# The gated-delta phase of a decoder layer: the next tile's head placed inside the levels of the current tile

## The diff under test

The head of tile t + 1 is cut into pieces that stand inside the levels of tile t: query products of tile t itself in level 0, decay rows in level 1, the output transposes of tile t - 1 in level 2, key products in level 3, mask transposes in level 4, the first inverse in level 5. On TensorE a piece stands between the two Y halves of a level. Within a level all X products come ahead of the XT products, with a semaphore of their own, and the last level has no X products. MT and XT have two buffers, and OSQ and SD share the space of NW. Two gate halves are computed ahead of the first tile, one in each tile's tail after VN's products, and two at the end. The upper half of NW is written by ScalarE. The loops of the levels are written out. Of the diff, most removed lines and renamed operands are left out here.

```diff
...
-        E, MT, QK, X, XT, Y = (sb(n, [P, H, P]) for n in ("E", "MT", "QK", "X", "XT", "Y"))
-        MS = [sb(f"MS{i}", [P, H, P]) for i in range(2)]
+        E, MS0, Y, X, QK = (sb(n, [P, H, P]) for n in ("E", "MF", "Y", "X", "QK"))
+        MT, XT, MS = ([sb(f"{n}{i}", [P, H, P]) for i in range(2)] for n in ("MT", "XT", "MS"))
...
-        OS, VP = (lambda o: quarter(4 if o else 7)), (lambda o: quarter(5 if o else 6))
-        filler = GateFiller(nc, g, x, "gdn", G_PREP, G_GDN, 6)
+        OS, VP = (lambda o: quarter(3 if o else 7)), (lambda o: quarter(2 if o else 6))
+        KKB = lambda t: two(6 if t else 4)
+        filler = GateFiller(nc, g, x, "gdn", G_PREP, G_GDN, 0)
...
+            def decay_rows(t):
+                for h in range(H):
+                    row = t * H + h
+                    ins = nc.tensor.matmul(two(6)[:, slot(h), :], g.ident[0:NT * H, row:row + 1].to_broadcast([NT * H, P]),
+                                           g.GCT[:, :], start=True, stop=True)
+                ins.then_inc(s["gcb_done"], 1)
+            def key_products(dst, t, src0, done):
+                cols = slice(t * P, (t + 1) * P)
+                for h in range(H):
+                    c, r = h // 2, HD * (h % 2)
+                    ins = nc.tensor.matmul(dst[:, slot(h), :], g.PT[r:r + HD, CG + 4 + c, cols],
+                                           g.PT[r:r + HD, src0 + c, cols], start=True, stop=True)
+                ins.then_inc(s[done], 1)
+            def mask_transposes(t):
+                pe.wait_ge(s["ms0_ready"], t + 1)
+                for h in range(H):
+                    ins = nc.tensor.transpose(two(6)[:, h, :], MS0[:, h, :], g.ident[:, :])
+                ins.then_inc(s["ms0_transposed"], 1)
+            def out_transposes(t):
                 pe.wait_ge(s["on_ready"], t + 1)
+                if t + 1 < NT:
+                    pe.wait_ge(s["diff_ready" if t + 2 < NT else "qk_ready"], min(t + 3, NT))
                 for c in range(4):
                     ins = nc.tensor.transpose(g.PS[:, 7, c * P:(c + 1) * P], O[:, c * P:(c + 1) * P], g.ident[:, :])
                 ins.then_inc(s["ot_done"], 1)
...
+            def between(t, l):
+                if l == 0:
+                    if t:
+                        pe.wait_ge(s["vn_ready"], 2 * t)
+                        pe.wait_ge(s["os_used"], t)
+                    else:
+                        pe.wait_ge(s["x0_ready"], 2)
+                    key_products(two(6), t, CG, "qk_done")
+                if l == 1 and t + 1 < NT:
+                    pe.wait_ge(s["qk_ready"], t + 1)
+                    decay_rows(t + 1)
+                if l == 2 and t:
+                    out_transposes(t - 1)
+                if l == 3 and t + 1 < NT:
+                    pe.wait_ge(s["diff_ready"], t + 2)
+                    if t:
+                        pe.wait_ge(s["ot_copied"], t)
+                    key_products(KKB(t + 1), t + 1, CG + 4, "kk_done")
+                if l == 4 and t + 1 < NT:
+                    mask_transposes(t + 1)
+            def state_scores(t):
                 if t:
                     pe.wait_ge(s["ot_copied"], t)
-                filler.products(pe, 1)
-                pe.wait_ge(s["ms0_ready"], t + 1)
+                    pe.wait_ge(s["s_ready"], 2 * t)
+                if t + 1 < NT:
+                    pe.wait_ge(s["x0_ready"], 2 * (t + 2))
                 for h in range(H):
-                    ins = nc.tensor.transpose(two(0)[:, h, :], MS[1][:, h, :], g.ident[:, :])
-                ins.then_inc(s["ms0_transposed"], 1)
-                with pe.Fori(0, LV // 2) as i:
-                    for p in range(2):
-                        pe.wait_ge(s["ms_ready"], i * 2 + (t * LV + p + 1))
+                    c, r = h // 2, HD * (h % 2)
+                    ins = nc.tensor.matmul(OS(h % 2)[:, c, :], g.PT[r:r + HD, CG + c, t * P:(t + 1) * P], g.S[r:r + HD, c, :],
+                                           start=True, stop=True)
+                ins.then_inc(s["os_done"], 1)
+            decay_rows(0)
+            key_products(KKB(0), 0, CG + 4, "kk_done")
+            filler.products(pe, 2)
+            mask_transposes(0)
+            for t in range(NT):
+                XTt = XT[t % 2]
+                for l in range(LV):
+                    M = MS[l % 2]
+                    pe.wait_ge(s["ms_ready"], LV * t + l + 1)
+                    for a in range(2):
+                        if l:
+                            pe.wait_ge(s["x_ready"], x_count(t, l - 1, a))
+                        else:
+                            pe.wait_ge(s["x0_ready"], 2 * t + a + 1)
+                            pe.wait_ge(filler.copied, filler.u)
+                        for h in range(4 * a, 4 * a + 4):
+                            ins = nc.tensor.matmul(two(0)[:, h, :], M[:, h, :], X[:, h, :], start=True, stop=True)
+                        ins.then_inc(s["y_done"], 1)
+                        if a == 0:
+                            between(t, l)
+                    if l == 0 and t:
+                        pe.wait_ge(s["os_used"], t)
+                        pe.wait_ge(s["s_ready"], 2 * t)
+                        pe.wait_ge(s["o_ready"], 2 * t - 1)
+                    if l < LV - 1:
...
+                            if l:
+                                pe.wait_ge(s["xt_ready"], n_count(t, l - 1, a))
+                            pe.wait_ge(s["y_copied"], n_count(t, l, a))
...
+                                ins = nc.tensor.matmul(two(2)[:, h, :], XTt[:, h, :], Y[:, h, :], start=True, stop=True)
                             ins.then_inc(s["xy_done"], 1)
+                    for a in range(2):
+                        if l == LV - 1:
+                            pe.wait_ge(s["xt_ready"], n_count(t, l - 1, a))
+                            pe.wait_ge(s["y_copied"], n_count(t, l, a))
+                        for h in range(4 * a, 4 * a + 4):
+                            ins = nc.tensor.matmul(two(4)[:, h, :], Y[:, h, :], XTt[:, h, :], start=True, stop=True)
+                        ins.then_inc(s["yx_done"], 1)
+                state_scores(t)
...
-                if t:
-                    pe.wait_ge(s["s_ready"], 2 * t)
-                    pe.wait_ge(s["ot_copied"], t)
-                pe.wait_ge(s["qk_masked"], t + 1)
...
-                pe.wait_ge(s["w_copied"], 2 * t + 2)
+                pe.wait_ge(s["nw_low_ready"], t + 1)
+                pe.wait_ge(s["nw_high_ready"], t + 1)
...
+                filler.products(pe, 1)
                 pe.wait_ge(s["vn_ready"], 2 * t + 2)
                 pe.wait_ge(s["kx_ready"], 2 * t + 2)
...
+                pe.wait_ge(s["qk_masked"], t + 1)
...
                 ins.then_inc(s["ov_done"], 1)
-            transposes(NT - 1)
+            filler.products(pe, 1)
+            out_transposes(NT - 1)
+            filler.products(pe, 1)
...
+            def key_matrix(t):
                 dve.wait_ge(s["decay_ready"], t + 1)
-                dve.wait_ge(s["kkqk_done"], t + 1)
+                dve.wait_ge(s["kk_done"], t + 1)
                 for sl in range(H):
                     h = head_of(sl)
...
+                nc.vector.tensor_tensor(MS0[:, :, :], MT[t % 2][:, :, :], mask_bc(g.LM[:, 0, :]), ALU.mult).then_inc(s["ms0_ready"], 1)
+            def query_matrix(t):
+                dve.wait_ge(s["qk_done"], t + 1)
+                nc.vector.tensor_tensor(QK[:, :, :], two(6), E[:, :, :], ALU.mult).then_inc(s["qk_ready"], 1)
+            def first_transpose(t):
                 dve.wait_ge(s["ms0_ready"], t + 1)
-                nc.vector.tensor_tensor(XT[:, :, :], mask_bc(g.ident[:, :]), MS[1][:, :, :], ALU.subtract).then_inc(s["ms0_used"], 1)
+                nc.vector.tensor_tensor(XT[t % 2][:, :, :], mask_bc(g.ident[:, :]), MS0[:, :, :], ALU.subtract)
+            def first_inverse(t):
                 dve.wait_ge(s["ms0_transposed"], t + 1)
+                if t:
+                    dve.wait_ge(s["y_done"], n_count(t - 1, LV - 1, 1))
                 for a in range(2):
                     q = slice(4 * a, 4 * a + 4)
-                    nc.vector.tensor_tensor(X[:, q, :], mask_bc(g.ident[:, :], 4), two(0)[:, q, :], ALU.subtract).then_inc(s["x_ready"], 1)
-                with dve.Fori(0, LV // 2) as i:
-                    for p in range(2):
+                    nc.vector.tensor_tensor(X[:, q, :], mask_bc(g.ident[:, :], 4), two(6)[:, q, :], ALU.subtract).then_inc(s["x0_ready"], 1)
...
+            def out_rows(t):
+                dve.wait_ge(s["ot_done"], t + 1)
+                nc.vector.scalar_tensor_tensor(out=g.OT[:, 4:8, t * P:(t + 1) * P], in0=g.PS[:, 7, :].rearrange("p (c i) -> p c i", c=4),
+                                               scalar=g.nw_col[:, 0:1], in1=g.PT[:, CZ:CZ + 4, t * P:(t + 1) * P],
+                                               op0=ALU.mult, op1=ALU.mult).then_inc(s["ot_copied"], 1)
+            def between(t, l):
+                if l == 0:
```

(171 more changed lines are left out.)

26 lines of the change are left out of this document (5 added, 21 removed).

## The computation

```python
kk = jnp.einsum('nbhid,nbhjd->nbhij', kc * bc, kc) * decay
a_mat = jnp.eye(C) + jnp.where(strict, kk, 0.0)
sol = lax.linalg.triangular_solve(a_mat, rhs, left_side=True, lower=True, unit_diagonal=True)
u, w = sol[..., :Dv], sol[..., Dv:]
qk = jnp.where(tril, jnp.einsum('nbhid,nbhjd->nbhij', qc, kc) * decay, 0.0)
def step(S, inp):
    u_i, w_i, qk_i, qd_i, kt_i, gl_i = inp
    v_new = u_i - jnp.einsum('bhcd,bhde->bhce', w_i, S)
    o = jnp.einsum('bhcd,bhde->bhce', qd_i, S) + jnp.einsum('bhij,bhje->bhie', qk_i, v_new)
    S = S * gl_i[..., None, None] + jnp.einsum('bhcd,bhce->bhde', kt_i, v_new)
    return S, o
```

## Where the time went without the edit

| | before |
|---|---|
| median of three runs | 1943.72 us |
| profiled execution, its own time | 1943.77 us |
| its span in the trace | 1942.2 us |
| TensorE busy over the span | 1772.5 us (91%) |
| VectorE busy | 652.4 us (34%) |
| ScalarE busy | 306.3 us (16%) |
| GpSimd busy | 417.7 us (22%) |
| first and last TensorE work of the phase | 563.92 us and 836.0 us |

### Its profile

How to read it: one execution, slowest core, us unless ns; L and a number is a source line. 1 busy time by engine, 2 the same in 40 slices (tenths; PEclk the granted TensorE clock), 3 DMA queues, 4 the chain that set the end, 5 groups by cost and what they waited for, 6 DMA issues and landing times. The chain is left out here.

```text
span 1942.2 us, 25784 instructions
## 1 busy us (share of the span) xinstructions
PE 1772.5 (91%) x10004; PEld 1354.2 (70%) x10004; DVE 652.4 (34%) x1106; ACT 306.3 (16%) x580; POOL 417.7 (22%) x570
## 2 busy tenths in 40 slices
PE   7999998885899889869999898999999999999958
PEld 6887764553778888858785354778777877787733
DVE  1470003345534444527133365312221222122206
ACT  0010000442331111121300101111111111111111
POOL 3100000110012322300000003444444444444200
PEclk8999999797999979979999988999999999999979
DMA  6577422001110000033321171799999999999737
GB/s 209 188 228 217 152 83 102 1 0 44 44 44 1 0 1 1 0 94 89 130 87 65 63 312 61 286 362 353 369 363 373 361 359 355 361 356 358 297 126 315
DMA packets 104695, 350.08 MB, mean 180 GB/s; under 512 B 17029, under 2 KB 37565, under 8 KB 85420
## 3 DMA queue, kind: packets, MB, share of 16 engines
q1 hardware_dynamic: 84180, 300.32, 42.6%
q0 software_dynamic: 20448, 48.85, 7.2%
HBM read 331.39 MB, written 34.05 MB: 188 GB/s over the span
## 5 line engine op out<-in xcount | busy, mean ns | idle before, releaser
L2032 PE MATMUL PS<-w_gu,moe_xt 128*96 128x128 f32 x2048 | 383.9, 274 | 0.0
L2031 PE MATMUL PS<-moe_xt,w_gu 128*128 128x96 f32 x1920 | 348.3, 263 | 3.5 <-DVE moe_xt L2143 3.5
L2031 PEld LDWEIGHTS PS<-moe_xt,w_gu 128*128 128x128 f32 x1920 | 291.1, 192 | 21.5 <-issue 21.5
L2032 PEld LDWEIGHTS PS<-w_gu,moe_xt 128*96 128x96 f32 x2048 | 254.8, 165 | 0.0
L351 PE MATMUL PS<-XT,in_w 128*128 128x260 f32 x1024 | 230.9, 387 | 8.5 <-DMA in_w<-in_w_in 8.5
L2043 PE MATMUL PS<-w_d,moe_ht 128*96 128x512 f32 x512 | 230.4, 593 | 0.4 <-issue 0.4
L351 PEld LDWEIGHTS PS<-XT,in_w 128*128 128x128 f32 x1024 | 195.4, 192 | 42.8 <-DMA in_w<-in_w_in 8.7
L1950 POOL DMA_INDIRECT rows<-scratch_h,gather_index x180 | 183.9, 1022 | 89.6 <-POOL gather_index L1943 51.3
L2043 PEld LDWEIGHTS PS<-w_d,moe_ht 128*96 128x96 f32 x512 | 78.6, 164 | 103.1 <-issue 103.1
L2149 DVE TENSOR_TENSOR moe_h<-moe_sg,PS 96x128 f32<-96x128 f32 x64 | 18.1, 283 | 347.5 <-ACT moe_sgt L2097 347.5
L1955 POOL DMA_INDIRECT scratch_expert_rows<-moe_y,moe_scol x64 | 61.0, 953 | 295.9 <-DVE moe_xt L2143 168.1
(11 more groups left out here) (431 smaller groups left out, 2029.3 us busy)
## 6 DMA issues: line engine op xcount, KB each, us to landing
w_gu<-in_w_exp_gate SPq DMA_DIRECT2D x64, 1024.0 KB
w_gu<-in_w_exp_up SPq DMA_DIRECT2D x64, 1024.0 KB
w_d<-in_w_exp_down SPq DMA_DIRECT2D x64, 1024.0 KB, 6.8
in_w<-in_w_in SPq DMA_DIRECT2D x16, 1024.0 KB, 6.5
fin_row<-scratch_expert_rows SPq DMA_DIRECT2D x16, 1024.0 KB, 20.2
OT<-in_cache_sb_k SPq DMA_DIRECT2D x24, 256.0 KB, 3.6
OT<-in_cache_sb_v SPq DMA_DIRECT2D x24, 256.0 KB, 2.9
VT<-in_w_in POOLq DMA_DIRECT2D x5, 1024.0 KB, 6.4
```

Of the source, the lines that this page charges most:

```text
L2031: nc.tensor.matmul(col_major, WG[w][:, j, k, P:2 * P], xt[b][:, k, :], start=first, stop=False)
L2032: nc.tensor.matmul(row_major, xt[b][:, k, :], WG[w][:, j, k, 0:P], start=False, stop=False)
```

## Forecast, written ahead of the run

TensorE was taken to bound the phase, at 68.5 us a tile; of at most 56 us gain, 8 us were kept back, so 48 us came off 1943.7, giving 1896 us, range 1884 to 1917.

## Measured

Faster: a run takes 2.4% less time than it did.

The changed kernel takes 1894.9 us (median of four runs, 1892.38 to 1897.89) against 1942.18 us before: the ratio is 0.9757, with a 95% interval from 0.9739 to 0.9776, so 47.3 us less by the medians. The profiled execution's span is 1890.7 us against 1942.2.

What follows compares the result with a forecast made beforehand.

Steps and rivals of the forecast that it cites:

- the place of the heads: Between tiles: tiles 1 to 3 lose the bare head, its products lying between products of the tile before; no separate size.
- A wait of about 0.5 us at each level: At each level's start on TensorE: X products first give VectorE two groups' time, so the 0.5 us wait should go.
- No last X: In each tile's last level: the change takes out two groups of products, 1.8 us.
- The later tiles lose 16 us each: In the phase's tiles behind the first: each could fall by 16 us.
- the first about 10: In the phase's first tile: it could fall by about 10 us, since its head stays.
- the end costs 2 to 3: Behind the last tile: two gate halves cost 2 to 3 us.
- At most 56 us: Over the whole phase: the gain of all tiles less the cost at the end is at most 56 us.
- 8 kept back: Over the whole phase: 8 us held back for late handoffs and VectorE slowed beside the denser GpSimd work.
- The granted clock: On TensorE in a tile: 14 us are waits and stretches at a granted clock of 0.80 to 0.82.
- The way to slower: At the 24 written-out levels: code-loading waits of 2.4 us each would return 58 us, about 1953 us; slower had chance 0.05.

## Looking back

### Why the prediction was right

I had forecast 1896 us and 48 us less; measured were 1894.9 us and 47.3 us. The mechanism was the forecast one; that the sum fits so closely is in part luck, because two wrong terms cancel.

**The main cause is the place of the heads.** Before, TensorE stood idle for 4.3 us in the second tile's head and ran the first Y products at half pace (3.78 us; 2.05 at a clock of 1.00) while the decays, key matrix, mask and first inverse were made; now this chain runs beside the levels of the tile before. With the heads alone put back behind the tails the phase is 254.4 us long against 222.9, 31.6 us more, and the kernel takes 1930.0 us. The head put back this way lacks the two gate halves (7.2 us) that stood in it before, so this is what its place is worth in the changed kernel, and not what the heads cost before. With only the order in the levels and the missing last X put into the kernel before, the phase is 260.9 us long, 12.9 us of the 50.9 less (1930.4 us). The 6.5 us between 260.9 and 254.4 go with the gate halves, query products and output transposes moved, which no run takes apart in the kernel before. On this one path the steps add up to the whole; taken singly out of the changed kernel they overlap: the gate half of each tail moved from the wait for VN to behind the outputs costs 13.2 us of the phase (1911.4 us), the old order in the levels 7.5 us (1901.9 us).

**A wait of about 0.5 us at each level should go because X comes first.** It went: with the order alone in the kernel before none of the 20 waits for X within the levels (9.7 us) is left, and in the changed kernel three of 1.9 us. But the order's saving does not add to that of the heads. With the old order put back into the changed kernel 11 of the 20 waits return (8.0 us): 8 of 0.48 us at level starts without a piece of the next head, and three of 1.36 us behind VectorE's long piece in level 3. At the other 9 a piece between the two Y halves hides the same wait.

**No last X, 1.8 us a tile.** The products are gone. In the kernel with the order alone the last level then waited 0.78 us for ScalarE's copy of Y; in the changed kernel the last level has no such wait.

**The later tiles lose 16 us each, the first about 10, the end costs 2 to 3.** The sum was nearly right, its distribution was not. Before, a tile counts from its first decay row to the next tile's, now from first Y to first Y products, the first with its head. The second, third and fourth tile became 18.6, 19.1 and 20.0 us shorter. The first became 3.9 us longer, 67.2 us against 63.3, since it now carries the second tile's head (4 us of products), a third gate half (3.6 us), and a head of its own that is 1.4 us longer: its first half waits 0.95 us for its weights. Without these it would have gained about 5 us, not 10. The end costs 2.8 us more (9.2 against 6.4), as forecast. So the first tile came out 14 us worse than forecast and the later ones together 9.6 us better, in part because each of these has one gate half less (3.6 us), which the first tile and the end now carry.

**At most 56 us, with 8 kept back.** In the phase 50.9 us were gained. The 8 us were meant for late handoffs and a slowed VectorE; these cost TensorE 2.7 us in waits, three of 0.64 us behind VectorE's mask product and 0.8 us for ScalarE's copies. The distance from 56 to 50.9 us is the balance of the tiles above, which contain these 2.7 us. The mask product is slowed as feared: 2.37 us beside a mask of GpSimd, 1.23 us where it starts ahead of GpSimd. The distance between 50.9 us in the traces and 47.3 us by the medians lies in the spread of whole runs: the profiled execution after is the shortest of 1892.4 to 1897.9 us, the one before (1943.8 us) stands near the top of 1940.2 to 1943.9 us.

**The granted clock was a part, not the cause.** With products that nothing reads in the waits of the kernel before, the clock was 1.00 in its last three tiles, the second tile took 64.3 us in place of 69.1, and the phase lost 9.6 us in that trace; the whole kernel did not get measurably faster (0.9987, interval to 1.0003). Waits cost their own length and, in some tails, the half pace behind them.

**The way to slower, code loading for the levels written out, did not appear.** TensorE waited for its sequencer once, 2.4 us at the phase's start, as before, and in no level; the bytes of the instruction queues rose from 0.91 to 1.00 MB.

### What to carry to other kernels

Where a chain over several engines precedes a loop that one engine fills, cut the next round's chain into pieces and put each beside a stage of the current round: the pieces cover the small waits of those stages as well, so do not add a better order's saving to theirs. Put work that nothing near waits for into the waits that remain, and count for each exposed wait not its length alone but also the products behind it, which can run at half pace. Measure such a change within its phase: in the five experiments the phase's difference to the whole change agreed with that of the medians within 4 us, while the stages ahead differed by up to 9 us from execution to execution.

### What the hardware showed beside that

Behind a wait of 0.86 us half pace can follow. The wait for VN stood in 12 tails (the kernel before, the one with the order alone, the one with the gate half of each tail moved behind the outputs), and in 5 of them TensorE ran at half pace behind it; in the 16 tails of the other four kernels, where products cover the wait, it did so in none. In the kernel with the gate half moved, TensorE's clock ahead of the first tile's wait for VN and behind it (the granted clock is the third number from the end):

```profile
626.00:630.30 4.30, 3.52 (x39) 3.32 (x38) 1.41 (x4) 0.59 (x1) 1.04 (x1) 1.00 0.00 0
630.38:635.20 4.82, 4.82 (x24) 4.82 (x25) 1.12 (x3) 0.00 (x0) 1.04 (x1) 0.54 0.01 3
```

TensorE had been busy but for that wait and short ones in the levels, and fell from 2.4 GHz to 1.2 GHz for nearly the whole stretch. Why the clock held in the other 7 tails is open. The Trainium skill, "TensorE: Matmul & The Clock Gate", section "HAM oscillation — how this bites in real kernels", shows a kernel whose waits for DMA between groups of products, several microseconds long, send the clock back, and advises an order in which TensorE stays busy. The trace agrees with the advice: in the changed kernel, whose longest wait from the first Y products to the phase's last is 0.64 us, the clock is 1.00 in all four tiles. It goes beyond the page in that a wait of 0.86 us was followed by half pace too.

VectorE's mask product with two SBUF inputs takes longer while GpSimd's mask runs (changed kernel, second tile):

```profile
655.07 2.36 POOL L1330 TENSOR_TENSOR gdn_MS<-gdn_MT,LM 128x1024 f32<-128x1024 f32 x1 [4.41 <-PE PS L1121]
656.14 2.37 DVE L1204 TENSOR_TENSOR gdn_MF<-gdn_MT,LM 128x1024 f32<-128x1024 f32 x1
```

GpSimd ends at 657.43 us after its usual 2.36 us; VectorE ends 1.08 us later, about its whole length of 1.23 us where it starts ahead of GpSimd. The Trainium skill, "SBUF — State Buffer", section "SBUF: two separate sides", says that GpSimd and a VectorE operation with two SBUF inputs need the same pair of ports, under an exclusive lock which whoever starts first holds for the whole instruction. These lines agree: GpSimd starts first and keeps its usual time, and VectorE seems to stand still until it ends.
